# Hybrid decoder layer: last projections ordered by token chunk, cached keys and values loaded into finished columns of h, output-stage loads further ahead

## The diff under test

The ten units of the last pair of q and k are done by token chunk (q0 q1 q2 k0 k1 k2 q3 k3 q4 k4), and the low and high halves of the last k weights are made a step sooner. The buffers of the cached keys and values are now cut from columns of h, 512 tokens wide, and a load waits only until the units that read those columns are done (`done_with`: 115, 116, 118 or 120 units). Zeroing, tables and queries of the sample part stand at THROUGH and THROUGH + 1, sample parts begin at THROUGH + 4. ScalarE takes the exponentials of a join behind the sample parts of its step. z of late joins has buffers of its own and is asked for before the join. In the output stage each weight tile is loaded straight into the place of its low part, four tiles ahead; gates have four buffers instead of three; branch outputs are loaded, rounded and subtracted in halves. The diff, cut to its core:

```diff
-        place = t["h_place"]
+        wide = nc.alloc_sbuf_tensor_at("sample_wide", [P, 2 * KD, NT], F32, offset=t["h_place"])
+        piece = lambda i, q: wide[:, 4 * i:4 * i + 4, q * CH:(q + 1) * CH]
+        place = t["h_place"] + 12 * 4 * NT
 
         def instead(name, shape, dtype=F32):
 
@@ -1164,16 +1167,19 @@
             place += (4 * math.prod(shape[1:]) + 31) // 32 * 32
             return x
 
-        t["oT_s"] = instead("oT", [P, PAIRS, NS])
-        k_sb = [[instead(f"k{c}_{i}", [P, PAIRS, CH if c < 3 else P]) for i in range(2 if c < 2 else 1)] for c in range(4)]
-        dec_v = [instead(f"v{i}", [P, KEYS, CH + 4]) for i in range(2)]
-        v_new = [instead(f"v_new{i}", [G * ST, PAIRS, P]) for i in range(2)]
-        q_all, k_all = instead("q_all", [P, PAIRS, G, NS]), instead("k_all", [P, PAIRS, G, NS])
+        t["oT_s"] = nc.alloc_sbuf_tensor_at("sample_oT", [P, PAIRS, NS], F32, offset=t["oT_place"])
+        k3 = piece(2, 2)[:, 0, :].rearrange("p (j c) -> p j c", c=P)
+        k_sb = [[piece(0, 0), piece(0, 2)], [piece(1, 0), piece(1, 2)], [piece(2, 0)], [k3]]
+        dec_v = [[piece(r, 1 + 2 * i) for r in range(3)] + [piece(2, 2)[:, 1 + i:2 + i, :]] for i in range(2)]
+        v_new = [piece(2, 2)[0:G * ST, 3, :].rearrange("p (j c) -> p j c", c=P), instead("v_new1", [G * ST, PAIRS, P])[:, :, :]]
+        q_all = wide[:, 0:12, 4 * CH:4 * CH + NS].rearrange("p (j g) t -> p j g t", g=G)
+        k_all = instead("k_all", [P, PAIRS, G, NS])
         q_diag = instead("q_diag", [P, SB, PAIRS * G, W])
...
+        z_late = [nc.alloc_sbuf_tensor_at(f"attention_z_late{i}", [P, 2 * P], F32, offset=sq_place + 4 * TC * i) for i in range(2)]
...
-        kind_of = lambda unit: unit // 5 % 2
+        BY_CHUNK = ((0, 0), (0, 1), (0, 2), (1, 0), (1, 1), (1, 2), (0, 3), (1, 3), (0, 4), (1, 4))
         stage_of = lambda unit: unit // 10
+        kind_of = lambda unit: unit // 5 % 2 if stage_of(unit) < SETS - 1 else BY_CHUNK[unit % 10][0]
+        chunk_of = lambda unit: unit % 5 if stage_of(unit) < SETS - 1 else BY_CHUNK[unit % 10][1]
+        tile_of = lambda unit: 2 * stage_of(unit) + kind_of(unit)
+        done_with = (10 * SETS - 5, 10 * SETS - 4, 10 * SETS - 2, 10 * SETS)
         loads, splits = {}, {}
         for n in range(5, 2 * SETS):
             T = max(0, step_of(8 * 5 * (n - 1) - 1) + 1)
+            soon = n == 2 * SETS - 1
             loads.setdefault(T, []).append(n)
-            splits.setdefault(T + 2, []).append((n, 0))
-            splits.setdefault(T + 3, []).append((n, 1))
+            splits.setdefault(T + 2 - soon, []).append((n, 0))
+            splits.setdefault(T + 3 - soon, []).append((n, 1))
...
-        z_of = lambda n: rows[of_rows(n)][:, 8 * 66:8 * 66 + 2 * P]
+        z_of = lambda n: rows[of_rows(n)][:, 8 * 66:8 * 66 + 2 * P] if n < LATE else z_late[n % 2][:, :]
         tokens = lambda n: slice(2 * P * (n % 8), 2 * P * (n % 8 + 1))
         LATE = next(n for n in range(8 * PAIRS) if begins(n) > THROUGH + 2)
         compared = lambda n: begins(n) + 1 + (n >= LATE)
         turned_at = lambda n: compared(n) + 2 + (n >= LATE)
+        asked_z = lambda n: compared(n) + (n < LATE)
...
-        FIRST = THROUGH + 5
+        FIRST = THROUGH + 4
...
-                for n in at_step(T, compared):
-                    weights_of_groups(act, n)
                 for unit in finished(T):
                     square(act, unit)
                 for kind, b, r in parts_at(T):
@@ -1521,6 +1531,8 @@
                         sample_copy(act, b, r)
                     if kind == "S" and r == 3:
                         sample_weights(act, b)
+                for n in at_step(T, compared):
+                    weights_of_groups(act, n)
                 if T < STEPS:
...
         def load_z(sp, n):
-            sp.wait_ge(s["joined"], 3 * (n + 1))
+            if n < LATE:
+                sp.wait_ge(s["joined"], 3 * (n + 1))
+            else:
+                sp.wait_ge(s["evac_done"], 10 * SETS)
+                sp.wait_ge(s["gated"], n - 1)
             sp.dma_start(z_of(n), dr["z"][BH + n // 8][:, tokens(n)]).then_inc(z_in[of_rows(n)], 16)
...
-                for n in at_step(T, compared, 1):
+                for n in at_step(T, asked_z):
                     load_z(sp, n)
...
             deep = len(k_sb[c])
             wait(pool, s["sample_s_done"], 4 * (b - deep) + c + 1)
             w = bank_of_keys(c)
-            pool.dma_start(k_sb[c][b % deep][:, :, :], dr["kT_c"][b, :, :, c * CH:c * CH + w]).then_inc(k_in[c][b % deep], 16)
+            pool.wait_ge(s["unit_done"], done_with[ready_with("K", b % deep, c)])
+            pool.dma_start(k_sb[c][b % deep], dr["kT_c"][b, :, :, c * CH:c * CH + w]).then_inc(k_in[c][b % deep], 16)
 
         def load_sample_values(pool, b, r):
             wait(pool, s["sample_pv_done"], 4 * (b - 2) + r + 1)
             m = slice(4 * r, min(4 * r + 4, KEYS))
-            pool.dma_start(dec_v[b % 2][:, m, 0:CH], dr["v_c"][b, :, m, :]).then_inc(dec_v_in[b % 2][r], 16)
+            pool.wait_ge(s["unit_done"], done_with[ready_with("V", b % 2, r)])
+            pool.dma_start(dec_v[b % 2][r], dr["v_c"][b, :, m, :]).then_inc(dec_v_in[b % 2][r], 16)
             if r == 3:
                 for g in range(G):
                     new = dr[f"v_s{g}"].rearrange("j (b t) c -> b t j c", t=ST)
-                    pool.dma_start(v_new[b % 2][g * ST:(g + 1) * ST], new[b]).then_inc(dec_v_in[b % 2][3], 16)
+                    pool.dma_start(v_new[b % 2][g * ST:(g + 1) * ST, :, :], new[b]).then_inc(dec_v_in[b % 2][3], 16)
+
+        def ready_with(kind, i, r):
+
+            if r == 3:
+                return 3
+            return 2 * i + (kind == "V")
 
         def loads_at(T):
 
-            keys = [(b, c) for b in range(SB) for c in range(4) if max(THROUGH, step_of_part.get(("S", b - len(k_sb[c]), c), 0)) == T]
-            values = [(b, r) for b in range(SB) for r in range(4) if max(THROUGH, step_of_part.get(("W", b - 2, r), 0)) == T]
+            free = lambda kind, b, r: step_of(8 * done_with[ready_with(kind, b, r)] - 1)
+            keys = [(b, c) for b in range(SB) for c in range(4)
+                    if step_of_part.get(("S", b - len(k_sb[c]), c), free("K", b, c) if b < 2 else 0) == T]
+            values = [(b, r) for b in range(SB) for r in range(4)
+                      if step_of_part.get(("W", b - 2, r), free("V", b, r) if b < 2 else 0) == T]
             return sorted([(b, "K", c) for b, c in keys] + [(b, "V", r) for b, r in values])
...
                 if T == THROUGH:
                     pool.wait_ge(s["unit_done"], 10 * SETS)
+                    for x in (q_diag[:, :, :, :], pen[:, :], own[:, :], sel[:, :, :]):
+                        pool.memset(x, 0.0).then_inc(s["sample_zeroed"], 1)
+                    load_tables(pool)
+                if T == THROUGH + 1:
+                    sample_queries(pool)
                 for b, kind, r in loads_at(T):
-                    if (b, kind, r) == (0, "V", 0):
-                        for x in (q_diag[:, :, :, :], pen[:, :], own[:, :], sel[:, :, :]):
-                            pool.memset(x, 0.0).then_inc(s["sample_zeroed"], 1)
-                    if (b, kind, r) == (1, "K", 0):
-                        sample_queries(pool)
-                        load_tables(pool)
                     if kind == "K":
...
+        w_lo_at = [first_lo, first_lo + W_BYTES] + [place + W_BYTES * i for i in range(2 * TILES - 2)]
...
+        w_raw = [nc.alloc_sbuf_tensor_at(f"finish_w_raw{i}", [P, KD, P], F32, offset=w_lo_at[i]) for i in range(2 * TILES)]
...
         def load_weights(sp, i):
-            wait(sp, s["w_lo_done"], i - 2)
             if i < TILES:
-                src, dst = dr["w_br"][i].rearrange("a p k c -> p a k c"), w_raw[i % 2][:, :, :].rearrange("p (a k) c -> p a k c", a=2)
+                src, dst = dr["w_br"][i].rearrange("a p k c -> p a k c"), w_raw[i][:, :, :].rearrange("p (a k) c -> p a k c", a=2)
             else:
-                src, dst = dr["w_o"][i - TILES], w_raw[i % 2][:, :, :]
-            sp.dma_start(dst, src).then_inc(w_in[i % 2], 16)
+                src, dst = dr["w_o"][i - TILES], w_raw[i][:, :, :]
+            sp.dma_start(dst, src).then_inc(w_in[i], 16)
 
         def load_branch(sp, c, a):
             wait(sp, s["side_done"], TILES * c)
             w = mine(c) if a == 0 else twidth(c)
             cols = slice(c * TC, c * TC + w)
-            sp.dma_start(o_raw[:, a, :, 0:w], dr[("o_a", "o_b")[a]].rearrange("k p t -> p k t")[:, :, cols]).then_inc(o_in[a], 16)
+            src = dr[("o_a", "o_b")[a]].rearrange("k p t -> p k t")
+            for k in (0, 2):
+                sp.dma_start(o_raw[:, a, k:k + 2, 0:w], src[:, k:k + 2, cols]).then_inc(o_in[a][k // 2], 16)
             if a == 0 and c == LAST:
                 sp.dma_start(z_raw[:, 0, :, w:w + NS], dr["z"][4:8].rearrange("k p t -> p k t")[:, :, SEQ:NT]).then_inc(z_in, 16)
 
         def load_gates(sp, n):
```

(108 more changed lines are left out.)

## The program it belongs to

```python
h = rmsnorm(x) * (1 + scale(c)) + shift(c)
qa, ka, va, za, qb, fb, ib, zb, ga, gb = split(h @ w_in)
# A: 3 groups x 8 heads x 64, (window, dilation) = (128,1), (512,4), (2048,16), ALiBi, QK-norm
#    prompt: dilated causal attention over its own keys
#    sample: the same over cache_kv_g0/g1/g2 (129 keys per query and group) and the new rows
o_a = sum over groups of softmax(lse)[g] * out[g]
branch_a = (o_a * silu(za)) @ w_branch_a
# B: HGRN2, 4 heads, f = lb + (1-lb) * sigmoid(fb); S = diag(f) S + (1-f) outer i; o = S^T silu(q)
branch_b = (rmsnorm(o_b) * silu(zb)) @ w_branch_b
merged = sigmoid(ga) * branch_a + sigmoid(gb) * branch_b
y = x + gate(c) * (merged @ w_out)
```

## Where the time went without the edit

| | |
|---|---|
| time, median of 3 | 3063.38 us (3059.82 to 3067.15) |
| profiled execution | 3075.02 us, span 3073.2 us |
| TensorE busy | 2856.1 us (93%) |
| VectorE, ScalarE, GpSimd busy | 1112.6, 1021.6, 489.0 us |
| mean DMA rate | 102 GB/s, 314.56 MB |

### One profiled run, no edit

One profiled execution on the slowest core, in us unless ns is written; L12 is line 12 of the kernel. 1 busy time (PEld: TensorE's weight loads), 2 busy tenths in 40 slices (PEclk: granted clock), 3 DMA queues, 4 the chain that ended last, 5 costly groups with the idle time before them and its releaser, 6 DMA issues. The chain is left out here.

```text
span 3073.2 us, 42531 instructions
## 1 busy us (share of the span) xinstructions
PE 2856.1 (93%) x16416; PEld 2538.4 (83%) x16416; DVE 1112.6 (36%) x2867; ACT 1021.6 (33%) x2118; POOL 489.0 (16%) x511
## 2 busy tenths in 40 slices
PE   5899999999899999999999999999999677599999
PEld 3688889999898999898888888888888444389999
DVE  4700001111165666563122334434433233433333
ACT  4511111111133333332445554454454233331111
POOL 2300000000033333332111111111111422040000
PEclk8999999999999999999999999999999787799999
DMA  6322222122222222222112122221321797563332
GB/s 210 100 78 67 72 82 97 66 69 76 90 70 84 93 96 74 100 81 68 50 35 65 54 60 79 76 63 52 98 72 53 231 377 262 167 206 117 117 116 73
DMA packets 264903, 314.56 MB, mean 102 GB/s; under 512 B 76416, under 2 KB 211648, under 8 KB 263424
## 3 DMA queue, kind: packets, MB, share of 16 engines
q1 hardware_dynamic: 246816, 248.59, 26.0%
q0 software_dynamic: 17888, 63.26, 5.8%
HBM read 213.39 MB, written 98.39 MB: 101 GB/s over the span
## 5 line engine op out<-in xcount | busy, mean ns | idle before, releaser
L1286 PE MATMUL attention_u<-h_hi,w_hi 128*128 128x424 f32 (+1 forms) x960 | 363.2, 378 | 5.9 <-PEq L1104 5.9
L1287 PE MATMUL attention_u<-h_lo,w_hi 128*128 128x424 f32 (+1 forms) x960 | 341.6, 356 | 0.0
L1288 PE MATMUL attention_u<-h_hi,w_lo 128*128 128x424 f32 (+1 forms) x960 | 341.1, 355 | 0.0
L1899 POOL TENSOR_TENSOR attention_sq_lo<-attention_sq,attention_sq_hi 128x424 fp32r<-128x424 f32 (+1 forms) x120 | 132.6, 1105 | 832.5 <-ACT attention_sq_hi L1449 832.5
L674 PE MATMUL hgrn_u<-h_hi,w_hi 128*128 128x424 f32 (+1 forms) x640 | 251.7, 393 | 4.7 <-PEq L580 4.7
L1286 PEld LDWEIGHTS attention_u<-h_hi,w_hi 128*128 128x128 f32 x960 | 181.9, 190 | 68.1 <-issue 64.5
L675 PE MATMUL hgrn_u<-h_lo,w_hi 128*128 128x424 f32 (+1 forms) x640 | 228.9, 358 | 0.0
L676 PE MATMUL hgrn_u<-h_hi,w_lo 128*128 128x424 f32 (+1 forms) x640 | 228.7, 357 | 0.0
L294 PE MATMUL project_acc<-h_hi,w_hi 128*128 128x424 f32 (+1 forms) x640 | 226.4, 354 | 0.0
L296 PE MATMUL project_acc<-h_hi,w_lo 128*128 128x424 f32 (+1 forms) x640 | 226.0, 353 | 0.0
L295 PE MATMUL project_acc<-h_lo,w_hi 128*128 128x424 f32 (+1 forms) x640 | 226.0, 353 | 0.0
(11 more groups left out here) (236 smaller groups left out, 5522.6 us busy)
## 6 DMA issues: line engine op xcount, KB each, us to landing
sample_k<-in_kT_c POOLq DMA_DIRECT2D x24, 1024.0 KB, 11.1
sample_v<-in_v_c POOLq DMA_DIRECT2D x24, 1024.0 KB, 10.9
scratch_values<-project_v_out SPq DMA_DIRECT2D x64, 256.0 KB, 2.0
scratch_gates<-hgrn_raw SPq DMA_DIRECT2D x64, 212.0 KB, 2.4
finish_gates<-scratch_gates SPq DMA_DIRECT2D x32, 424.0 KB, 3.5
scratch_sums<-attention_o_out SPq DMA_DIRECT2D x48, 264.0 KB, 2.6
attention_rows<-scratch_sums SPq DMA_DIRECT2D x64, 198.0 KB, 2.9
attention_v<-scratch_values SPq DMA_DIRECT2D x96, 128.0 KB, 2.6
```

The costliest lines, as they stand in the source:

```text
L1286: pe.matmul(bank, w_hi[kind][:, k, :], h_hi[:, k, c], start=(k == 0), stop=False)
L1287: pe.matmul(bank, w_hi[kind][:, k, :], h_lo[:, k, c], start=False, stop=False)
L1288: mm = pe.matmul(bank, w_lo[kind][:, k, :], h_hi[:, k, c], start=False, stop=(k == KD - 1))
```

## On the chip

The edit saved 1.1% of the run time.

The kernel took 3028.33 us (median of 4 runs, 3026.05 to 3032.62) beside 3061.6 us before (3059.6 to 3067.15): a ratio of 0.9892, 95% interval 0.988 to 0.9905, or 33 us less. The profiled executions differ by more (spans 3073.2 and 3024.1 us): the one of the kernel before took 3075.02 us, longer than any of its other runs. What happens ahead of that matmul they leave out; it is told in the part on the prediction. Beside the experiments the kernel before was run again, 3061.72 us (10 runs) beside the first four and 3063.72 us (7 runs) beside the last two, and each experiment's gain is counted against its own of these.

What follows compares the result with a forecast made beforehand. The stretch behind the projections was taken as bound by transfers first, by waits in the engines' order later. Gains of 21 + 6 + 5 + 5 = 37 us gave 3063.4 - 37 = 3026 us, range 3004 to 3048.

Steps and rivals of the forecast that it cites:

- The large term: End of projections: 8 MB of cached keys and values fetched early take 21 us off the transfer-saturated stretch.
- The three small ones: Gains of 6 us from moved weights of groups, 5 from earlier z, 5 in the output stage.
- the second: Attention stage: weights of groups move behind copies of turned sample probabilities, counted at 6 us.
- The strongest way to a slower kernel: Projections: early cache transfers delay last key weights, TensorE stalls, join rows still queue; about 3075 us, slower 0.05.
- it gave back little: Stretch behind the projections: the low TensorE clock gives back little; no us counted.
- The order in the attention stage: Weights of groups behind copies of turned sample probabilities; ScalarE waited 79.9 us, TensorE 28.7; counted at 6 us.
- the first scores start a step earlier: Behind the last projection: first sample scores begin one step earlier, named beside the 21 us; no size of its own.
- moving ScalarE's exponentials of a join behind the copies of sample probabilities: Attention stage: saves part of TensorE's 28.7 us wait, 11.2 in one piece; VectorE still waits; 6 us.
- z ahead of the join: Late joins: z loads before the join; VectorE waited 19.6 us for it, 5 counted, mostly in the tail.
- The output stage: After the last join: halved branches and further weight loads together give 5 us.
- Halves: Start of the output stage: halved branches take about 2 us off the first wait of 14.4 us.
- The further weight loads: Output stage: they take off most of the 4.0 us waited behind the low halves of weights.

Runs made afterwards that it cites:

- the first four: Against the changed kernel: all early loads held, 3050.66 us; held with old order, 3051.3; old order with loads early, 3035.31; old output stage, 3032.45.
- the last two: Against the changed kernel: only the cached values of the first two sequences held, 3037.53 us; z asked for late as before, 3038.03 us.

## Looking back

### Why the prediction was right, and which of its terms were not

The forecast was 3026 us in a range of 3004 to 3048, a sum of four gains of 21, 6, 5 and 5 us. The kernel took 3028.33 us, 33.3 us less than before where 37 were forecast. The large term was right in mechanism and size. The three small ones came out near their sizes, but most of the second arose in a place that the forecast had not named. That the sum is so close is partly luck.

**The main cause: 8 MB of the cached keys and values cross while TensorE still projects.** Between the last projection and the last sample scores the kernel is bound by transfers: before, 54 MB of cache and about 18 MB of other traffic at a mean of 311 GB/s; after, 63 MB in all at the same 311 GB/s. The forecast took 8 MB at 375 GB/s, 21 us; exactly it is 8.39 MB, or 22.4 us. With all cache loads held back until the last projection unit the kernel took 3050.66 us, 22 us more, and its last sample scores came 21.0 us later, at 222.3 instead of 201.3 us behind the last projection. With only the cached values held back, three of the eight early loads, they came 7.3 us later. The cost on the other side was small: while the early loads ran, TensorE was busy 38.71 of 40 us, against 39.71 before, and from the first projection matmul of the attention stage to the last it took 957.8 us with the loads early and 958.4 us with them held, so the last key weights did not stall it. The strongest way to a slower kernel, cache loads that delay those weights, did not occur. The granted TensorE clock of the stretch was 0.78 before and 0.80 after; it gave back little, as forecast.

**The order in the attention stage, forecast at 6 us, gave about 6 us by the traces, but only 1.2 us of it where the forecast looked.** Two of its steps failed. First, the forecast let the first scores start a step earlier. They start 35.8 us behind the last projection, against 34.9 before: they wait not for keys but for the queries, which go out to DRAM and come back, and TensorE was idle for 19.5 us in front of them. GpSimd copies the queries as soon as they land, and the first score follows at 2431.65 us:

```profile
2429.33 2.22 POOL L1875 COPY sample_q_diag<-sample_wide 64x256 f32<-64x256 f32 x6 [12.96 <-DMA sample_wide<-scratch_qT_s]
```

Second, moving ScalarE's exponentials of a join behind the copies of sample probabilities was to save part of a stall. The stall moved instead. VectorE waits in order for the rows of a join (16.7 us in one piece), the exponentials wait for VectorE (15.5 us), and the copy of the prompt's turned probabilities stands behind them on ScalarE, so TensorE waited 16.6 us for that copy, where it had waited 11.2 us for the sample's. With the old order of exponentials and the old first step, and the loads early, the last scores came at the same 201.3 us, and the 3.8 us by which the last weighing of values was later shrank to 1.2 us at the start of the output stage.

The rest was gained ahead of the last projection, where the forecast held that nothing changes. The same move also puts the exponentials of the earlier joins behind ScalarE's squares of the projection units. With the old order of the exponentials the pass over the projection units took 962.5 us, with the new one 957.8 us, both from a start at 1438.1 us. (The first sample step, put back together with the order, comes only behind the projections.) The joins begin about 390 us into the pass. At 444 us the two still run level, a twelfth of the units later the new order is 1.7 us ahead, and at the end 4.7 us. The three kernels with the exponentials in the old place, the one before among them, took 961.5 to 962.5 us for this pass, the five with the new place 957.4 to 960.5 us. TensorE's waits from 1830 to 2394 us for VectorE's work on a join's rows fell, the old order first:

```profile
PE attention_t L1335 <- DVE attention_rows L1625: 5.9, 9, 1.8
```

```profile
PE attention_t L1335 <- DVE attention_rows L1625: 2.7, 7, 0.5
```

By the medians the old order costs 6.9 us, with intervals that overlap. With the loads held it showed only 0.6 us (3051.3 against 3050.66 us, where GpSimd's old order came back too), so the size of this term stays open between 0 and 7 us.

**z ahead of the join, forecast at 5 us, gave more.** With z asked for behind the join again the kernel lost 7.6 us, and its output stage started 7.7 us later: 4.4 us of that were lost behind the last weighing of values, the tail in which the forecast put most of it, 2.4 us between the first and the last sample scores, and 0.9 us before any late z was asked for, which is scatter. VectorE waited for z 17.7 us in all, against 4.8, and TensorE for VectorE's work on a join's rows 27.1 us, against 18.8. In the tail the turned joins, the last three of them, came at 4.2 us distance where it had been 5.4 us. TensorE's order of time, the start of each in the first column, the kernel before and then after:

```profile
2667.94 0.69 PE L1345 MATMUL attention_t<-ident,attention_rows 128*128 128x128 f32 x2 [4.76 <-DVE attention_rows L1606]
2673.39 0.69 PE L1345 MATMUL attention_t<-ident,attention_rows 128*128 128x128 f32 x2 [4.77 <-DVE attention_rows L1606]
```

```profile
2623.37 0.69 PE L1357 MATMUL attention_t<-ident,attention_rows 128*128 128x128 f32 x2 [5.35 <-DVE attention_rows L1618]
2627.59 0.69 PE L1357 MATMUL attention_t<-ident,attention_rows 128*128 128x128 f32 x2 [3.54 <-DVE attention_rows L1618]
2631.82 0.69 PE L1357 MATMUL attention_t<-ident,attention_rows 128*128 128x128 f32 x2 [3.54 <-DVE attention_rows L1618]
2642.20 0.72 PE L2226 MATMUL finish_sides<-finish_o_hi,first_br_hi 128*128 128x424 f32 x1 [9.69 <-DVE finish_o_lo L2171]
```

**The output stage, forecast at 5 us, gave 3 to 4 us.** With the old stage put back the kernel took 3032.45 us. Halves shorten the start by 2.8 us (12.9 to 10.1 us from the last join), close to the 2 us forecast. The further weight loads, forecast at most of 4.0 us, are the part that failed: within the stage only 0.6 us was gained. The wait for low halves of weights did fall as forecast, but a wait for the gated products grew beside it, so that little of it was left. TensorE's waits after 2640 us, after the change:

```profile
PE finish_sides L2226 <- DVE finish_o_lo L2171: 9.7, 1, 9.7
PE finish_sides L2226 <- DVE finish_gates L2179: 3.6, 3, 1.2
PE finish_sides L2226 <- POOL finish_w_lo L2112: 1.2, 1, 1.2
PE finish_bank L2241 <- POOL finish_w_lo L2112: 1.2, 1, 1.2
```

Taken out one at a time, the four parts cost 22.2 + 6.9 + 7.6 + 4.0 = 40.7 us by the medians, more than the 33.3 us that the whole gained. So the prices do not simply add: they overlap, or the small ones, whose runs scatter by several us, are a little too large.

### What to carry to other kernels

Where a stretch runs at the limit of its transfers, a byte moved out of it into a stretch that is bound by compute is worth nearly its transfer time (here 2.4 to 2.6 us for each load of 1024 KB, against 2.8 us at 375 GB/s), and this can be priced beforehand from two lines of the profile: MB that find a free place in time, over the rate of the saturated stretch. To find the place, order the last work on a large operand by columns, not by the output it makes, so that parts of it die early. Moving an instruction past a wait helps there only if every engine in the chain gets past it: a wait that VectorE still takes in order comes back at the next instruction that needs VectorE. And look at the whole range over which the moved instruction runs: here it saved more in the projections than in the stretch for which it was moved, and milestones that start behind the projections do not show that.

### What was not expected of the hardware

Small loads on SyncE's queue share the DMA engines with the cache loads of GpSimd's queue, and pay for it. Issues of 96 KB of queries, with the median time to landing, in the kernel before, after, and with all loads held:

```profile
sample_q_all<-scratch_qT_s SPq DMA_DIRECT2D x4, 96.0 KB, 3.4
```

```profile
sample_wide<-scratch_qT_s SPq DMA_DIRECT2D x4, 96.0 KB, 12.8
```

```profile
sample_wide<-scratch_qT_s SPq DMA_DIRECT2D x4, 96.0 KB, 23.8
```

The same four loads take 3.4, 12.8 or 23.8 us, by how much of the cache was still on its way (nothing, about 4 MB, about 12 MB), and with all loads held SyncE needed 18.68 us to issue them, against 4.84 after and 2.64 before:

```profile
2415.10 18.68 SPq L1765 DMA_DIRECT2D sample_wide<-scratch_qT_s  x4
```

With all loads held the last of them landed at 2453.4 us, within 1 us of the last of the cache loads issued beside them (2454.2 us). The packets show why. From 2421 to 2449 us both queues got the same number of packets through, but not the same number of bytes (packets, MB, share of the engines; q0 carries the cache, q1 the loads of SyncE):

```profile
q0 software_dynamic: 2568, 9.52, 94.3%
q1 hardware_dynamic: 2570, 0.63, 11.1%
```

So the queue with the small packets got half of the turns and 6% of the bytes. The Trainium skill, page "DMA: Bandwidth & Descriptors", section "Queues, rings and completion order", says that each DMA engine takes turns between the queues that have work for it, a packet at a time. These counts agree with it.

The rate itself was higher than one might plan with: 375 GB/s in a stretch of 40 us before, 371 after. The same page, section "Bandwidth", gives about 358 GB/s to each core when both cores of an HBM domain stream, and 425 GB/s for a single transfer of 16 MB with one core alone; here one core ran alone, and the measured 375 lies between them. Both rates contain stores and small loads beside the cache.
